# Loading, splitting and multiplying the input in two halves of 260 columns at the start of a decoder-layer kernel

## What was changed

x is loaded in six pieces: the first 260 columns of two slices at a time in four loads, then the other 260 columns in two loads of four slices, behind weight block 1. Block 0 is loaded in two halves. ScalarE rounds the eight first halves with block 0's two halves between them, loads the sine table and takes the sine behind them, rounds block 1, squares the eight first halves, and then rounds and squares the eight second halves. VectorE computes the remainders by halves. TensorE takes blocks 0 and 1 with the first half of the columns, then both with the second half; the first group of square sums is now the first half of the columns, and the groups and the spread stand at other steps. `WARM` goes from 17 to 12.

```diff
-WARM = 17
+WARM = 12
...
             def load_x(c):
-                eng.dma_start(x[:, 2 * c:2 * c + 2, :], xT[:, 2 * c:2 * c + 2, :]).then_inc(x_loaded[c], 16)
+                eng.dma_start(x[:, 2 * c:2 * c + 2, 0:HALF], xT[:, 2 * c:2 * c + 2, 0:HALF]).then_inc(x_loaded[c], 16)
+
+            def load_rest(c):
+                eng.dma_start(x[:, 4 * c:4 * c + 4, HALF:T], xT[:, 4 * c:4 * c + 4, HALF:T]).then_inc(
+                    rest_loaded[c], 16)
 
             eng.dma_start(cols[:, :], cols_d).then_inc(cols_loaded, 16)
             load_x(0)
-            load_block(0)
+            eng.dma_start(raw(0)[:, 0:512], wblk[0][:, 0:512]).then_inc(first_loaded, 16)
             load_x(1)
+            eng.dma_start(raw(0)[:, 512:1024], wblk[0][:, 512:1024]).then_inc(raw_loaded[slot_of(0)], 16)
             load_x(2)
             load_x(3)
             load_block(1)
+            load_rest(0)
+            load_rest(1)
             eng.dma_start(consts[:, :, :], consts_d).then_inc(consts_loaded, 16)
...
-            def project(n, split_from=False, behind=()):
-                wait_low(pe, n, 1)
+            def project(n):
+                wait_low(pe, n)
                 if n >= 2:
 
                     pe.wait_ge(slot_read, n - 1)
                 for kt in range(KT):
-                    if split_from:
-                        pe.wait_ge(h_split, kt + 1)
+                    hi, lo = weight(n, kt)
+                    ins = three([(slot(n)[:, a, :], hi, lo, halves(h_hi[:, kt, :])[:, a, :],
+                                  halves(h_lo[:, kt, :])[:, a, :]) for a in range(2)], kt == 0, kt == KT - 1)
+                ins.then_inc(split_done, 1)
+
+            def project_half(n, a, behind=()):
+
+                wait_low(pe, n, 1)
+                for kt in range(KT):
+                    if n == N_U:
+                        pe.wait_ge(h_split, KT * a + kt + 1)
                     if kt == KT // 2:
                         wait_low(pe, n)
                     hi, lo = weight(n, kt)
                     ins = three([(slot(n)[:, a, :], hi, lo, halves(h_hi[:, kt, :])[:, a, :],
-                                  halves(h_lo[:, kt, :])[:, a, :]) for a in range(2)], kt == 0, kt == KT - 1)
+                                  halves(h_lo[:, kt, :])[:, a, :])], kt == 0, kt == KT - 1)
                     for after, work in behind:
                         if kt == after:
                             work()
-                ins.then_inc(split_done, 1)
+                if a == 1:
+                    ins.then_inc(split_done, 1)
...
-            def strip_sums(r):
+            def strip_sums(a):
                 pe.wait_ge(consts_loaded, 16)
-                pe.wait_ge(x_squared, 4 * r + 4)
-                for a in range(2):
+                pe.wait_ge(x_squared, KT * (a + 1))
+                for r in range(2):
...
-            project(N_U, split_from=True)
-            project(N_U + 1, behind=((0, lambda: strip_sums(0)), (2, lambda: strip_sums(1)), (4, spread_sums)))
+            project_half(N_U, 0)
+            project_half(N_U + 1, 0)
+            project_half(N_U, 1, behind=((3, lambda: strip_sums(0)),))
+            project_half(N_U + 1, 1, behind=((6, lambda: strip_sums(1)), (7, spread_sums)))
             project(N_U + 2)
...
+            for kt in range(KT):
+                high_x(kt, 0)
+                if kt == 1:
+                    act.wait_ge(first_loaded, 16)
+                    nc.scalar.activation(w_hi[:, 0, 0:512], raw(0)[:, 0:512], ACT.Copy).then_inc(hi_done, 1)
+                if kt == 3:
+                    wait_raw(act, 0)
+                    nc.scalar.activation(w_hi[:, 0, 512:1024], raw(0)[:, 512:1024], ACT.Copy).then_inc(hi_done, 1)
             nc.scalar.preload_act_table_set("trig_and_small")
-            for kt in range(KT):
-                act.wait_ge(x_loaded[kt // 2], 16)
-                nc.scalar.activation(h_hi[:, kt, :], x[:, kt, :], ACT.Copy, scale=col("g_mix", kt)).then_inc(
-                    h_hi_done, 1)
-                if kt == 1:
-                    wait_raw(act, 0)
-                    for part in (slice(0, 512), slice(512, 1024)):
-                        nc.scalar.activation(w_hi[:, 0, part], raw(0)[:, part], ACT.Copy).then_inc(hi_done, 1)
-                    act.wait_ge(angle_done, 2)
-                    nc.scalar.activation(sm[:, 14:16, :], sm[:, 12:14, :], ACT.Sin).then_inc(polar_done, 1)
+            act.wait_ge(angle_done, 2)
+            nc.scalar.activation(sm[:, 14:16, :], sm[:, 12:14, :], ACT.Sin).then_inc(polar_done, 1)
             high(1)
             for kt in range(KT):
-                nc.scalar.activation(square_of(kt), x[:, kt, :], ACT.Square).then_inc(x_squared, 1)
+                square_x(kt, 0)
+            for kt in range(KT):
+                high_x(kt, 1)
+            for kt in range(8):
+                square_x(kt, 1)
             nc.scalar.preload_act_table_set("natural_log_exp_and_others")
...
-            split_low(0)
+            split_low(0, 0)
+            split_low(1, 0)
             low_half(0, 0)
-            split_low(1)
+            split_low(2, 0)
+            split_low(3, 0)
             low_half(0, 1)
-            for kt in range(2, KT):
-                split_low(kt)
+            for kt in range(4, KT):
+                split_low(kt, 0)
             low_half(1, 0)
             low_half(1, 1)
+            for kt in range(KT):
+                split_low(kt, 1)
```

More of the change, by code:

```diff
@@ L279, in build @@
         x_loaded = [sem(f"x_loaded{i}") for i in range(4)]
+        rest_loaded = [sem(f"rest_loaded{i}") for i in range(2)]
+        first_loaded = sem("first_loaded")
         cols_loaded = sem("cols_loaded")
@@ L700, in spread_sums @@
             def spread_sums():
-                pe.wait_ge(x_squared, KT + 1)
+                pe.wait_ge(x_squared, 17)
                 feature_sums(2, (HALF, HALF)).then_inc(x_summed, 1)
@@ L1192, in _, with high_x, square_x @@
             nc.scalar.activation(sm[:, 11, :], sm[:, 9, :], ACT.Exp)
-            nc.scalar.preload_act_table_set("trig_and_small")
-            for kt in range(KT):
-                act.wait_ge(x_loaded[kt // 2], 16)
-                nc.scalar.activation(h_hi[:, kt, :], x[:, kt, :], ACT.Copy, scale=col("g_mix", kt)).then_inc(
-                    h_hi_done, 1)
-                if kt == 1:
-                    wait_raw(act, 0)
-                    for part in (slice(0, 512), slice(512, 1024)):
-                        nc.scalar.activation(w_hi[:, 0, part], raw(0)[:, part], ACT.Copy).then_inc(hi_done, 1)
-                    act.wait_ge(angle_done, 2)
-                    nc.scalar.activation(sm[:, 14:16, :], sm[:, 12:14, :], ACT.Sin).then_inc(polar_done, 1)
+            def high_x(kt, a):
+                act.wait_ge(*((x_loaded[kt // 2], 16) if a == 0 else (rest_loaded[kt // 4], 16)))
+                nc.scalar.activation(halves(h_hi[:, kt, :])[:, a, :], halves(x[:, kt, :])[:, a, :], ACT.Copy,
+                                     scale=col("g_mix", kt)).then_inc(h_hi_done, 1)
+            def square_x(kt, a):
+                nc.scalar.activation(halves(square_of(kt))[:, a, :], halves(x[:, kt, :])[:, a, :],
+                                     ACT.Square).then_inc(x_squared, 1)
+            for kt in range(KT):
[6 more added lines that the diff above has]
+                    nc.scalar.activation(w_hi[:, 0, 512:1024], raw(0)[:, 512:1024], ACT.Copy).then_inc(hi_done, 1)
+            nc.scalar.preload_act_table_set("trig_and_small")
+            act.wait_ge(angle_done, 2)
+            nc.scalar.activation(sm[:, 14:16, :], sm[:, 12:14, :], ACT.Sin).then_inc(polar_done, 1)
             high(1)
             for kt in range(KT):
-                nc.scalar.activation(square_of(kt), x[:, kt, :], ACT.Square).then_inc(x_squared, 1)
+                square_x(kt, 0)
[3 more added lines that the diff above has]
+                square_x(kt, 1)
             nc.scalar.preload_act_table_set("natural_log_exp_and_others")
@@ L1274, in _ @@
             place_gains(1)
-            act.wait_ge(h_split, KT)
+            act.wait_ge(h_split, 2 * KT)
             act.wait_ge(own_ready, 2)
@@ L1526, in _, with split_low @@
             dve.wait_ge(angle_done, 2)
[L1528 to L1531, removed]
+            def split_low(kt, a):
+                dve.wait_ge(h_hi_done, KT * a + kt + 1)
+                stt(out=halves(h_lo[:, kt, :])[:, a, :], in0=halves(x[:, kt, :])[:, a, :], scalar=col("g_mix", kt),
+                    in1=halves(h_hi[:, kt, :].bitcast(F32))[:, a, :], op0=ALU.mult, op1=ALU.subtract).then_inc(
+                    h_split, 1)
             def low(n):
```

## What the kernel has to compute

```python
def _rmsnorm(x, g):
    xf = x.astype(jnp.float32)
    y = xf * lax.rsqrt(jnp.mean(xf * xf, axis=-1, keepdims=True) + EPS)
    return (y * g.astype(jnp.float32)).astype(x.dtype)

h = _rmsnorm(x, lp['g_mix'])          # x: 512 prompt rows and 8 sample rows, 1024 features
proj = h @ lp['w_in']
q, k, v, u = jnp.split(proj, [SB_WIDTH, 2 * SB_WIDTH, 3 * SB_WIDTH], axis=-1)
```

## Baseline

| | |
|---|---|
| median of 3 runs | 326.21 us (324.07 to 327.24) |
| profiled execution: its time, its span on the slowest core | 323.52 us, 321.6 us |
| busy share of the span: TensorE, VectorE, ScalarE | 95%, 65%, 52% |
| TensorE busy from 10.5 to 18.2 us, granted clock | 6.80 of 7.70 us, 1.00 |
| TensorE busy from 18.2 to 28 us, granted clock | 9.31 of 9.80 us, 1.00 |
| TensorE busy from 36 to 72 us, granted clock | 36.00 of 36.00 us, 1.00 |
| chain that ended last, by engine | TensorE 74%, DMA 15%, ScalarE 3%, VectorE 2% |

### Profiler output for the unedited kernel

One profiled execution on the slowest core, in us unless ns is written; L12 is line 12 of the kernel. 1 busy time (PEld: TensorE's weight loads), 2 busy tenths in 40 slices (PEclk: granted clock), 3 DMA queues, 4 the chain that ended last, 5 costly groups with the idle time before them and its releaser, 6 DMA issues.

```text
span 321.6 us, 9418 instructions; the slowest of 8 cores (314.9 to 321.6 us)
## 1 busy us (share of the span) xinstructions
PE 304.6 (95%) x4042; PEld 269.2 (84%) x4042; DVE 207.7 (65%) x563; ACT 165.8 (52%) x314; POOL 9.5 (3%) x25
## 2 busy tenths in 40 slices
PE   8989999998999969999999999999999999999892
PEld 7869999997999859999999899779987777777660
DVE  6889796769999986633933241601486766676582
ACT  4797999559393755882542012121284444452464
POOL 1001000200005000000000010000000000000000
PEclk9999999999999997999999999999999999999998
DMA  7995033920215999999994999934999999999911
GB/s 165 305 313 188 3 74 71 321 68 2 68 65 169 324 303 167 314 321 340 336 312 145 349 305 339 338 126 142 328 317 340 330 343 320 331 314 337 382 58 33
DMA packets 25029, 75.64 MB, mean 235 GB/s; under 512 B 5096, under 2 KB 7288, under 8 KB 24604
## 3 DMA queue, kind: packets, MB, share of 16 engines
q1 hardware_dynamic: 24590, 73.86, 72.2%
q0 software_dynamic: 320, 1.05, 0.9%
q10 hardware_dynamic: 78, 0.13, 0.1%
HBM read 73.13 MB, written 0.87 MB: 230 GB/s over the span
## 4 chain that ended last, share of the span: by engine, by line
PE 74%; DMA 15%; ACT 3%; DVE 2%; issue 2%; SPq 1%; DVEq 0%
PE aux L801 10%; DMA w_raw<-in 9%; PE pj L801 9%; PE pj L645 7%; PE pj L651 7%; PE pj L647 6%; PE pj L646 6%; DMA v_after<-in 6%; PE pj L653 6%; PE pj L652 6%; PE aux L751 2%; PE aux L875 1%; PE aux L900 1%; PE aux L889 1%; SPq L531 1%
## 5 line engine op out<-in xcount | busy, mean ns | idle before, releaser
L645 PE MATMUL pj<-h_hi,w_hi 128*128 128x260 f32 x128 | 37.6, 294 | 1.3 <-DVE w_lo L1541 0.7
L647 PE MATMUL pj<-h_hi,w_lo 128*128 128x260 f32 x128 | 36.2, 282 | 0.0
L646 PE MATMUL pj<-h_lo,w_hi 128*128 128x260 f32 x128 | 36.1, 282 | 0.0
L1179 ACT ACTIVATE w_hi<-w_raw 128x1024 fp32r<-128x1024 f32 x25 | 26.4, 1055 | 16.6 <-PE pj L647 9.1
L645 PEld LDWEIGHTS pj<-h_hi,w_hi 128*128 128x128 f32 x128 | 24.1, 188 | 3.5 <-issue 1.7
L1536 DVE TENSOR_TENSOR w_lo<-w_raw,w_hi 128x1024 fp32r<-128x1024 f32 x20 | 24.4, 1218 | 1.1 <-ACT w_hi L1179 0.9
L646 PEld LDWEIGHTS pj<-h_lo,w_hi 128*128 128x128 f32 x128 | 24.1, 188 | 0.3 <-issue 0.2
L647 PEld LDWEIGHTS pj<-h_hi,w_lo 128*128 128x128 f32 x128 | 24.1, 188 | 0.0
L1443 ACT ACTIVATE mt_u<-mt_u 128x3 f32<-128x3 f32 x22 | 4.4, 202 | 27.6 <-DVE mt_u L1979 27.6
L651 PE MATMUL pj<-w_hi,h_hi 128*128 128x256 f32 x64 | 18.4, 288 | 0.0
L653 PE MATMUL pj<-w_hi,h_lo 128*128 128x256 f32 x64 | 18.0, 281 | 0.0
(11 more groups left out here) (411 smaller groups left out, 859.0 us busy)
## 6 DMA issues: line engine op xcount, KB each, us to landing
w_raw<-in SPq DMA_DIRECT2D x54, 512.0 KB, 10.0
h_under<-in SPq DMA_DIRECT2D x18, 512.0 KB, 12.4
x_under<-in SPq DMA_DIRECT2D x16, 512.0 KB, 10.6
spare<-in SPq DMA_DIRECT2D x8, 512.0 KB, 10.0
k_after<-in SPq DMA_DIRECT2D x8, 512.0 KB, 13.1
v_after<-in SPq DMA_DIRECT2D x8, 512.0 KB, 14.7
cmat<-in SPq DMA_DIRECT2D x5, 512.0 KB, 12.2
x<-in SPq DMA_DIRECT2D x4, 520.0 KB, 9.2
```

Of the source, the lines that this page charges most:

```text
L645: pe.matmul(out, s_hi, m_hi_, start=first, stop=False)
L646: pe.matmul(out, s_hi, m_lo_, start=False, stop=False)
L647: ins = pe.matmul(out, s_lo, m_hi_, start=False, stop=last)
L1179: nc.scalar.activation(w_pair(n)[0], raw(n), ACT.Copy).then_inc(hi_done, 1)
```

## Measured

Change in run time: +1.6%.

The changed kernel takes 330.93 us (329.48 to 331.76, 4 runs) where the kernel before takes 326.27 us in the same series: a ratio of 1.0163, with a 95% interval of 1.0106 to 1.0220. By the medians that is 4.7 us, or 1.4%. The profiled execution took 331.76 us; its slowest core spans 329.8 us, and all rows of after are that core's unless another is named.

What follows compares the result with a forecast made beforehand. TensorE was taken as the limit nearly everywhere, busy for 95% of the span. A 0.4 us gain at block 1 and a later read summed to plus 1.5 us, about 1.1 at the end: 327.3 us, range 324.2 to 330.0.

Steps and rivals of the forecast that it cites:

- the sum of the forecast: Whole kernel: plus 1.5 us at block 2, about 1.1 of it counted at the end, giving 327.3 us.
- Early start, small gain: TensorE's blocks 0 and 1: first product near 8.8 us, block 1 near 14.9 instead of 18.17, only some 0.4 us gained.
- the forecast gain of 0.4 us: Block 1's start: of 3.3 us earlier, only some 0.4 gained, as 2.9 us of block 0's products are still owed.
- Which queue holds the read: Read of block 0's result: VectorE's later copy moves it from 27.23 to about 28.8 us, block 2 to about 30.
- a second argument for the same 1.5 us: TensorE's order before block 2: late square sums and spread leave root and read uncovered, idling it about 3 us.
- the strongest way to slower: TensorE: idle stretches of 2.5 and 3 us halve speed for some 6 us of products, about 330.5 us; slower 0.13.
- How much reaches the end: From block 2 to the kernel's end: of plus 1.5 us, about 1.1 counted at the end.
- 16 half passes behind block 1's rounding: ScalarE: eight half squares at 0.31 us, then eight half gain products at 0.35 to 0.43, done near 20.1 us.

Runs made afterwards that it cites:

- both repairs: Changed kernel with second square sums at step 1, spread at step 4, and seven unused constant products in TensorE's two waits; ratio to the kernel before 1.0084.

## Review

### Why the prediction failed

The forecast was 327.3 us, within 1% of before, and at most 330.0; measured were 330.93 us, 1.6% slower.

**The main cause.** The step that failed is the clock: the sum of the forecast put the cost of a lower clock at nothing, and about 3 us were measured by the end of block 4. The new order leaves TensorE two waits, 2.06 us before block 1 and 2.58 us before block 2, and a stretch at a lower granted clock behind each (0.58 from 16 to 20 us, 0.66 from 33 to 38 us, against 1.00 before), and it makes the read of block 0's result, for which block 2 waits, late. With both waits filled by seven products that nothing uses, the clock stayed at 1.00 on all eight cores and the column scales, the first work behind block 4, started at 48.1 us instead of 51.3: 3.2 of the 5.7 us by which the change had put them off, 1.5 us for each stretch and the rest from an earlier start of block 1 in that profile. The other 2.5 us are the later read itself. The final time follows less sharply: with the waits filled the ratio to the kernel before fell from 1.0163 (1.0106 to 1.0220) to 1.0110 (1.0073 to 1.0147), two intervals that overlap, so that the split of the 4.7 us at the end is less certain than that of the 5.7 us.

**Early start, small gain: right in kind, 0.7 us short.** The first product was put at 8.8 us and block 1 near 14.9; they came at 8.91 and 15.60. That is 2.57 us ahead of before, less than the 2.9 us of products that block 0 still owed, so that nothing was left of the forecast gain of 0.4 us. ScalarE ended its eighth half at 12.34 us instead of 11.5, after 0.90 us of waiting for the second half of weight block 0. The table load of 1.28 us did stand between the last first half of x and block 1's rounding, which came at 13.79 us instead of about 13. With the load moved behind that rounding, the wait before block 1 on the slowest core was 1.34 instead of 2.06 us.

**Which queue holds the read: in part wrong.** The prediction took VectorE's queue as the limit, with the read of block 0's result at 28.8 us. In the changed kernel VectorE waits 1.58 us for ScalarE, ScalarE 3.64 us for TensorE's second group of square sums, and the read comes at 31.1 us. The prediction saw that this group and the spread stand too late to be covered by products, but as a second argument for the same 1.5 us, not as the longer chain. The kernel before with only these two moved to the late steps started block 2 1.9 us later and took 1.0089 of its time. In the changed kernel they cost less, as VectorE's queue is nearly as long: at full clock, with the waits filled, the read came at 29.5 us behind the late sums, and with the sums early too at 29.2 us, with no idle time before it on any core, close to the 28.8 forecast. So of the 4.1 us at block 2 some 2.1 are VectorE's queue, which was put at 1.5, and 0.4 the late sums; the rest is mainly the low clock behind the first wait, 1.5 us on six of the eight cores.

**The clock: named, but priced as a side case.** Lower clock behind the two idle stretches was given as the strongest way to slower, with 330.5 us, 3.2 us above the forecast; the price was near what was measured, but slower got a chance of 0.13. The lower clock came on every core, behind block 2's start on all eight. The rows of before to go by were those with the clock at 1.00; none of them held a wait of 2 us in this stage, the longest being 0.65 us. That was no evidence that longer waits cost nothing. Further on, the trace of the kernel before does hold one, on the same core:

```profile
118.67 0.28 PE L647 MATMUL pj<-m_hi,w_lo 128*128 128x256 f32 x1 [2.56 <-issue]
```

Two windows of that core, around it and behind it:

```profile
116.00:120.00 4.00, 1.37 (x14) 0.88 (x15) 3.41 (x5) 0.95 (x1) 0.00 (x0) 1.00 0.99 295
120.00:124.00 4.00, 4.00 (x32) 3.87 (x31) 1.32 (x3) 1.36 (x4) 0.00 (x0) 0.65 1.10 121
```

Behind 2.56 us of idle time the granted clock averages 0.65 there. That such a wait can bring the lower clock could have been read before the change.

**How much reaches the end: too little.** Of 1.5 us the prediction counted 1.1. Of the 5.7 us at the column scales 4.7 show in the time, and with both repairs 2.1 us there go with 2.7 us at the end (0.84% of 323.73). These shares are rough, as the end of the slowest core varies; nothing behind this stage gave the loss back to speak of.

**The halves themselves have a price.** The prediction had 16 half passes behind block 1's rounding, 6.0 us of them, and put their end near 20.1 us. On the slowest core they took 5.7 us and ended at 20.5 us (median of the cores 20.9), since the rounding itself came late. Against the kernel before they are still a cost. Groups of ScalarE from 5 to 24 us (busy us, mean ns of one, idle before); after:

```profile
L1217 ACT ACTIVATE h_hi<-x,cols 128x260 fp32r<-128x260 f32 x16 | 7.0, 501 | 1.1 <-DMA x<-in 0.9
L1221 ACT ACTIVATE kT<-x 128x260 f32<-128x260 f32 x8 | 2.7, 405 | 0.0
L1221 ACT ACTIVATE scratch<-x 128x260 f32<-128x260 f32 x8 | 2.7, 404 | 0.0
```

and before:

```profile
L1196 ACT ACTIVATE h_hi<-x,cols 128x520 fp32r<-128x520 f32 x8 | 5.4, 723 | 1.9 <-DMA x<-in 1.9
L1206 ACT ACTIVATE scratch<-x 128x520 f32<-128x520 f32 x4 | 2.2, 621 | 0.0
L1206 ACT ACTIVATE kT<-x 128x520 f32<-128x520 f32 x4 | 2.2, 621 | 0.0
```

A half pass takes 501 and 405 ns where a whole one takes 723 and 621, so that ScalarE is busy 12.4 us instead of 9.8. Its squares end at 23.4 us instead of 21.5, although x began to arrive earlier. With four places mended (waits filled, sums early, sine later, VectorE's input gain later) block 2 still started 1.8 us late and the ratio was 1.0115, with the squares ending at 23.9 us. That ScalarE's queue holds the read there is shown, the read waiting for the root and the root for the squares; that the halves alone make it longer is not. The sine's table load of 1.28 us, which in the kernel before ran at 5.64 us, ahead of ScalarE's first pass over x, then ran at 14.91 us on the slowest core, ahead of the squares, and no run put it back. The Trainium skill, page "ScalarE: Activation LUTs", section "What ACT_TABLE_LOAD costs", gives an activation a fixed part beside 0.833 ns for each element of a row, larger with a pointer operand, and an overlap of some 93 ns between neighbours. By its figures a half product takes 496 ns and the 16 added passes would cost about 2.2 us, an estimate; the trace has 501 ns and, over these groups, 2.6 us, near these figures.

What stays open: in every kernel, that of before included, some cores show a lower clock between 116 and 128 us, most of them behind another wait of TensorE, of up to 3.4 us, and which cores do differs from profile to profile. It blurs the end of the slowest core by several microseconds. It was three of eight cores before and five of eight in the changed kernel, one profile each; whether the change makes it more frequent is not shown.

### What to carry to other kernels

When work is reordered to start an engine earlier, follow the chain to the next hand-over (here sums, root, read, next block) and look at which products still cover it: an early start of 1.6 us was worth little against a wait of 2.6 us later. Give each new wait of TensorE a second price, the products that then run at half clock: look through the whole trace of the kernel before for a wait of that length and what the clock did behind it, and test the price by filling the wait with products that nothing uses. Halving a pass on ScalarE doubles its fixed part (279 ns by the 501 and 723 ns above, an estimate), which counts where that engine's queue ends just ahead of what the others wait for.

### What the runs showed of the hardware that was not expected

Behind waits of 2.06 and 2.58 us the clock fell a microsecond or so after the work had resumed: products of 260 columns went from one every 0.12 us to one every 0.22 us, from the level of 2.4 GHz to that of 1.2. The Trainium skill, page "TensorE: Matmul & The Clock Gate", section "What's actually happening", names two states of the clock, half and full; the spacing in the trace agrees. The drop did not hit all cores alike: the wait of some 2.06 us before block 1 was followed by it on six of eight cores in the changed kernel and, with the sums early, on three of eight. These three then waited 1.51 us before block 2 and kept a clock of 1.00, while the other five waited 2.6 us there and had the drop. The kernel before, with its late sums alone and a wait of 2.59 us, had it on five of eight cores.
